# TensorE's branch between the expert paths put in front of the first gather, which goes half by half

**Profile.** One profiled execution on the slowest core, in us unless ns is written; L12 is line 12 of the kernel. 1 busy time (PEld: TensorE's weight loads), 2 busy tenths in 40 slices (PEclk: granted clock), 3 DMA queues, 4 the chain that ended last, 5 costly groups with the idle time before them and its releaser, 6 DMA issues.

```text
span 1422.0 us, 20723 instructions
## 1 busy us (share of the span) xinstructions
PE 1386.1 (97%) x8122; PEld 1175.6 (83%) x8122; DVE 1133.2 (80%) x1285; ACT 785.8 (55%) x856; POOL 6.8 (0%) x9
## 2 busy tenths in 40 slices
PE   5998999999999999999999999999999999999999
PEld 4987898998897878788788888887887787888887
DVE  3799997878798778989989898998887667666564
ACT  1655443335463747767777778666675433544442
POOL 0000000000000000000000000000000000000000
PEclk9999999999999999999999999999999999999999
DMA  9976698987554547999999999965454335456643
GB/s 355 346 289 221 224 352 325 325 293 252 167 176 139 174 177 267 349 350 308 341 345 320 338 354 337 332 230 178 148 182 147 116 124 173 135 162 210 195 163 111
DMA packets 200464, 345.84 MB, mean 243 GB/s; under 512 B 10592, under 2 KB 89024, under 8 KB 196288
## 3 DMA queue, kind: packets, MB, share of 16 engines
q1 hardware_dynamic: 193392, 338.71, 69.4%
q10 hardware_dynamic: 6992, 6.02, 1.4%
HBM read 343.66 MB, written 1.05 MB: 242 GB/s over the span
## 4 chain that ended last, share of the span: by engine, by line
PE 77%; DVE 12%; issue 4%; ACT 3%; DMA 2%; SPq 1%; DVEq 0%; ACTq 0%
PE ps L1480 20%; PE ps L1481 19%; PE ps L1482 19%; PE ps L1548 5%; DVE wlo L2426 4%; PE ps L1550 3%; ACT whi L694 2%; PE ps L2039 1%; DMA Z<-in_ada_w 1%; PE ps L1585 1%; PE ps L2282 1%; DVE Z L2886 1%; PE ps L2322 1%; DMA raw<-in_h_w_in 1%; PE ps L1526 1%
## 5 line engine op out<-in xcount | busy, mean ns | idle before, releaser
L2426 DVE TENSOR_TENSOR wlo<-raw,whi 128x2048 fp32r<-128x2048 f32 (+2 forms) x195 | 425.2, 2191 | 79.6 <-ACT whi L694 72.7
L694 ACT ACTIVATE whi<-raw 128x2048 fp32r<-128x2048 f32 (+2 forms) x195 | 357.7, 1836 | 226.8 <-PE ps L1482 188.5
L1480 PE MATMUL ps<-whi,AHL 128*128 128x512 f32 (+1 forms) x816 | 321.1, 394 | 6.3 <-DVE wlo L2426 3.4
L1482 PE MATMUL ps<-whi,AHL 128*128 128x512 f32 (+1 forms) x816 | 312.1, 383 | 0.0
L1481 PE MATMUL ps<-wlo,AHL 128*128 128x512 f32 (+1 forms) x816 | 312.1, 382 | 0.0
L1480 PEld LDWEIGHTS ps<-whi,AHL 128*128 128x128 f32 x816 | 153.6, 188 | 45.2 <-DVE wlo L2426 11.2
L1482 PEld LDWEIGHTS ps<-whi,AHL 128*128 128x128 f32 x816 | 153.6, 188 | 28.2
L1481 PEld LDWEIGHTS ps<-wlo,AHL 128*128 128x128 f32 x816 | 153.7, 188 | 24.8
L1480 PE MATMUL ps<-whi,HH 128*128 128x512 f32 x432 | 171.6, 397 | 1.1 <-DVE HL L3478 0.6
L1482 PE MATMUL ps<-whi,HL 128*128 128x512 f32 x432 | 168.4, 390 | 0.0
L1481 PE MATMUL ps<-wlo,HH 128*128 128x512 f32 x432 | 168.4, 390 | 0.0
(11 more groups left out here) (416 smaller groups left out, 1908.5 us busy)
## 6 DMA issues: line engine op xcount, KB each, us to landing
raw<-in_w_in SPq DMA_DIRECT2D x26, 1024.0 KB, 5.2
raw<-in_ada_w SPq DMA_DIRECT2D x25, 1024.0 KB, 6.5
raw<-in_moe_w_up SPq DMA_DIRECT2D x24, 1024.0 KB, 7.0
raw<-in_h_w_in SPq DMA_DIRECT2D x16, 1024.0 KB, 6.0
raw<-in_moe_w_gate SPq DMA_DIRECT2D x16, 1024.0 KB, 7.4
raw<-in_moe_w_down SPq DMA_DIRECT2D x16, 1024.0 KB, 6.7
acc<-in_moe_w_down SPq DMA_DIRECT2D x16, 1024.0 KB, 7.6
Z<-in_ada_w SPq DMA_DIRECT2D x14, 1024.0 KB, 7.7
```

The source lines that it names most:

```text
L694: act.activation(whi[:, h, 0:n], w.at[s][:, 0:n], ACT.Copy).then_inc(w_hi, 1)
L1480: pe.matmul(o, sh, mh, start=first, stop=False)
L1482: return pe.matmul(o, sl, mh, start=False, stop=last)
L2426: dve.tensor_tensor(wlo[:, h, 0:n], w.at[s][:, 0:n], whi[:, h, 0:n].bitcast(fp), ALU.subtract)\
```

**Old kernel.**

- time, median of 3 (lowest to highest): 1421.56 us (1421.46 to 1421.6)
- profiled execution: time / span: 1423.83 us / 1422.0 us
- TensorE matmul busy (share of the span): 1386.1 us (97%)
- TensorE weight load busy: 1175.6 us (83%)
- VectorE busy: 1133.2 us (80%)
- ScalarE busy: 785.8 us (55%)
- mean DMA rate: 243 GB/s
- mean granted clock of TensorE: 0.998

**Computes.**

```python
def moe_swiglu(h, router_w, wg, wu, wd):
    ...
    t = h.reshape(bsz * s, d)
    logits = (t @ router_w).astype(jnp.float32)
    top_logits, top_idx = lax.top_k(logits, TOP_K)
    top_w = jax.nn.softmax(top_logits, axis=-1)
    gates = jnp.einsum('tk,tke->te', top_w, jax.nn.one_hot(top_idx, N_EXPERTS, dtype=jnp.float32)).astype(h.dtype)
    y = jnp.zeros_like(t)
    for e in range(N_EXPERTS):
        y = y + gates[:, e:e + 1] * swiglu(t, wg[e], wu[e], wd[e])
    return y.reshape(bsz, s, d)
```

**Patch.** TensorE reads the flag and branches behind one keep-busy product in place of four. The first gather becomes a function that stands as the first thing in each path, and does the high and low parts of the first input half before it begins the second half. The waits for `chosen` and `t_high` move with it, and the wait for a free PSUM pair is written out as a constant.

```diff
--- before.py
+++ after.py
@@ -2172,30 +2172,32 @@
             for i in range(TT):
                 ins = pe.matmul(ps[:, logit_bank, 16:24], onesb[:, :], choiceb[:, i, :], start=i == 0, stop=i == TT - 1)
             ins.then_inc(small_mm, 1)
-            keep_busy(w, 4)
+            keep_busy(w, 1)
             pe.wait_ge(crowd_set, 1)
             crowd = pe.value_load(crowded[0:1, 0:1], min_val=0, max_val=1)
-            pe.wait_ge(pick_set, 1)
-            pe.wait_ge(t_split, TT)
             gather_banks = []
             for q in range(2):
-                gather_banks.append(pair(w))
-                for k in range(4):
-                    o = ps[:, gather_banks[q] + k // 2, SEQ * (k % 2):SEQ * (k % 2) + SEQ]
-                    for i in range(TT):
-                        pe.matmul(o, t_high[:, i, 512 * q + 128 * k:512 * q + 128 * (k + 1)], chosen[:, i, :],
-                                  start=k % 2 == 0 and i == 0, stop=False, skip_group_check=True)
-            for q in range(2):
-                for i in range(TT):
-                    if q == 0:
-                        pe.wait_ge(tile_low, i + 1)
-                    for k in range(4):
-                        o = ps[:, gather_banks[q] + k // 2, SEQ * (k % 2):SEQ * (k % 2) + SEQ]
-                        ins = pe.matmul(o, t_low[:, i, 512 * q + 128 * k:512 * q + 128 * (k + 1)], chosen[:, i, :],
-                                        start=False, stop=i == TT - 1, skip_group_check=True)
-                ins.then_inc(e_gather, 1)
+                _, bank = w.next_pair()
+                gather_banks.append(bank)
             w.next_pair()
             assert w.pair == PAIR_MOE
+
+            def first_gather():
+
+                pe.wait_ge(pick_set, 1)
+                pe.wait_ge(t_split, TT)
+                for q in range(2):
+                    pe.wait_ge(ps_free, PAIR_MOE - 6 + q)
+                    for part in (t_high, t_low):
+                        for i in range(TT):
+                            if q == 0 and part is t_low:
+                                pe.wait_ge(tile_low, i + 1)
+                            for k in range(4):
+                                o = ps[:, gather_banks[q] + k // 2, SEQ * (k % 2):SEQ * (k % 2) + SEQ]
+                                ins = pe.matmul(o, part[:, i, 512 * q + 128 * k:512 * q + 128 * (k + 1)], chosen[:, i, :],
+                                                start=part is t_high and k % 2 == 0 and i == 0,
+                                                stop=part is t_low and i == TT - 1, skip_group_check=True)
+                    ins.then_inc(e_gather, 1)
 
             def experts(tiles):
                 with pe.Fori(0, N_EXPERTS - 1) as e:
@@ -2203,8 +2205,10 @@
                 expert(w.after_groups(N_EXPERTS - 1, E_PAIRS), N_EXPERTS - 1, tiles, True)
 
             with pe.If(crowd > 0):
+                first_gather()
                 experts(TT)
             with pe.Else():
+                first_gather()
                 with pe.Fori(0, N_EXPERTS // 2 - 1) as e:
                     two_experts(w.after_groups(2 * e, E_PAIRS_2 // 2), e)
                 two_experts(w.after_groups(N_EXPERTS - 2, E_PAIRS_2 // 2), N_EXPERTS // 2 - 1, True)
```

**Outcome.** The edit hardly moved the run time (+0.15%).

| | before | changed |
|---|---|---|
| time, median | 1421.64 us (20 runs) | 1423.71 us (20 runs) |
| ratio to before, 95% interval | | 1.0015 (1.0009 to 1.0021) |
| profiled execution: time / span | 1423.83 us / 1422.0 us | 1423.51 us / 1421.7 us |
| TensorE matmul busy | 1386.1 us | 1383.6 us |
| mean granted clock | 0.998 | 0.996 |

One of the changed kernel's executions took 3511.3 us and is left out of the comparison.

A forecast was written before the change was run, and what follows sets the result against it. TensorE was taken as the bound; units would start at 529.1 + 3.7 (gather) + 0.4 (transposes) + 1.7 (low clock) = 534.9 against 536.4 before, gaining 1.5 us: 1420.3 us, range 1418.7 to 1422.0.

The forecast's parts named there:

- the gain would be near 3 us: Whole change: size of the gain if no low clock followed the gap, bounded by the eviction chain of ACT and DVE.
- What bounds the stretch: Before the place transposes: TensorE bounds, and its 2.73 us standstill is the branch, not the DVE semaphore the trace names.
- The branch's price: Branch ahead of the gather: costs 2.5 us if its first 1.6 us were gather draining, otherwise all 4.09 us.
- The favourable figure of 2.5 us: Branch without the draining of the gather: costs 2.5 us, so the gather starts at 529.1 in place of 527.40.
- the predicted gain: Start of the expert units: 534.9 after against 536.4 before, 1.5 us gained; nothing with the long branch.
- the low-clock term: Behind the gap moved ahead of the gather: clock at 0.53 over 3.6 us, 1.7 us lost, as before.
- The forecast's own way to the slower side: Branch costs its full 4.09 us and the longer gap doubles the low-clock stretch, 1.8 us more: 1423.4 us; slower 0.05.
- the copies of ScalarE and VectorE stay hidden: Behind the gather: ACT and DVE need 0.99 and 1.3 us for the first half, hidden behind the second.
- the forecast's reason why the gain should last: After the gather: ScalarE's conversions wait on TensorE, so most of the 1.5 us gain should last.

**Why the prediction was wrong.**

**The main cause.** The change left TensorE bare for 4.40 us in front of the gather where it had stood still for 2.73 us behind it, and in the profiled execution the granted clock stood at 1.2 GHz for twice as long: 6.8 us, from about 526.9 to 533.7 us, against 3.4 us, from about 535.8 to 539.2, before. The work it fell on was the gather, which the first expert product and the next conversion wait for. The gather took 6.56 us. With seven more keep-busy products in the gap, and nothing else changed, the clock stayed at 2.4 GHz, the gather took 3.91 us, and the kernel fell from 1423.71 to 1421.51 us, the time of before. Some of the gap was the change's own doing: three of the four keep-busy products were cut, about 1.3 us by the 1.97 us of the four and the 0.68 us of the one; no run kept the four. The Trainium skill, "TensorE: Matmul & The Clock Gate", Part 1, states these two clock levels and that the recent activity of the array decides between them; by that rule the added products should hold the clock up through the branch, and the traces agree (1.0 over the gather with them, 0.54 without).

**What the clock does not explain.** The forecast said that with no low clock the gain would be near 3 us. The kernel with the gap filled had none and gained nothing (1421.51 us, against 1421.48 for the kernel before beside it). The branch on the path and the waits for copies and conversions, below, used up that gain.

**What bounds the stretch: right.** The forecast took the 2.73 us in front of the place transposes for the branch and not for the semaphore that the trace names. With the branch moved ahead, the transposes follow the gather with no gap, and with the path that runs placed right behind the branch, the branch took 0.09 us and the gap was 1.62 us, so most of the gap is the branch.

**The branch's price: within its bounds, but not the figure used.** The forecast had 2.5 us if the rest was the draining of the gather, 4.1 us if not. It took 3.36 us, and just as long with eight products queued ahead. So the gather began 4.4 us behind the flag (the start of the load of `crowded`), where it had begun 1.6 us behind it (527.40 - 525.8). The favourable figure of 2.5 us, on which the predicted gain stood, had it begin 3.3 us behind the flag: 1.1 us too early. Of that, 0.86 us is the branch; the rest lies in the steps around it. The forecast had the load through 0.8 us after its start, where its row gives 0.49 us, and the branch entered the sequencer 0.9 us after it (524.1 - 523.2).

**The step that failed: the low-clock term.** The forecast expected the low clock, but at its size in the kernel before, 3.6 us at 0.53 for 1.7 us lost, although it had the gap growing to 3.6 us (it was 4.40). In the trace of the changed kernel the low stretch lasted 6.8 us, and the gather alone lost 6.56 - 3.91 = 2.65 us, 0.95 us more than the term. (With the same branch and gap but the old order of the gather, one trace had 3.4 us of low clock, in an execution 1.3 us under its kernel's median.) The forecast's own way to the slower side, 1423.4 us with a chance of 0.05, had two conditions. One came true, the doubled low stretch. The other, the full 4.09 us for the branch, did not, and the waits that made up for it stood nowhere in the forecast: that 1423.4 lies so near to 1423.71 is in part luck. Still, 0.05 was little for it, with the gap itself growing.

**A term that was missing.** The forecast said that the copies of ScalarE and VectorE stay hidden. They do for the first expert product, but the next weight conversion stands behind the copy of the second half on ScalarE. It began 13.5 us behind the flag in place of 8.2 (536.73 - 523.2, 533.97 - 525.8), and TensorE waited 1.14 us for it at 541.42. With the clock held up that wait was still 0.66 us, and the first expert product waited 0.25 us for the copies. So the forecast's reason why the gain should last, that ScalarE's conversions wait on TensorE, did not hold here either: TensorE waited for a conversion.

**The sum as measured.** The gather began 2.8 us later behind the flag and took 2.4 us longer (6.56 against 4.2), and the gap of 2.7 us behind it was gone: the first expert product came 2.4 us later (11.3 against 8.9). The kernel before then lost 1.7 us to its own low stretch, which the changed one did not. The new wait adds 1.14 us: 2.4 - 1.7 + 1.1 = 1.8 us, and the traces stand 2.3 us apart at the end of the first pass of the loop over pairs of experts. For the rest, 0.5 us, the trace shows only an idle stretch of 0.37 us in the weight loads at 547.1, also for low parts; how much of it that explains stays open. From the forecast gain of 1.5 us to the 2.3 us lost it is 3.8 us: 1.1 from the branch, 0.95 from the low clock, 0.2 from a gather of 3.91 us and not 3.7, and 1.6 from the waits and the rest.

**The order of the gather** was not what cost the 2 us: alone it gave 1421.57 us, and the moved branch with the old order gave 1423.68 us.

**What to carry to other kernels.**

A gap that is moved is not the same gap: ask how long the array is bare in the new place and what runs right behind it, and give the low stretch of the clock behind a longer gap a range that reaches up to double the old one. If a branch has to stand on the path, give the array filling products that last nearly as long as the branch, or put the likely path right behind it. The second way moves the jump to the end of that path: here it came back there as 2.17 us of idle time and a low stretch of the clock, and both ways gave the time of before (1421.51 and 1421.47 us). Whether the jump is cheaper where time is to spare, no run shows. Copies that release the next conversions must be followed one step further than the first product that needs them.

**What the runs showed of the hardware.**

- A compare-and-branch of TensorE's sequencer over the body of the other path took 3361 ns in three traces, with one or eight products queued ahead of it, the jump over the other body at the end of the path 3327 ns, and the branch 4093 and 4597 ns where the gather was queued ahead of it; these two ended some 2.3 to 2.5 us behind the last gather product. Why they are longer stays open. Falling through to the body right behind it, the branch took 93 ns, and backwards in the loop at most 246 ns, so a jump is not dear as such; no run varied its distance alone. The Trainium skill, "Runtime: NRT & Kernel Launch", Instruction fetch mechanics, says that a taken branch to a target outside the sequencer's present pages stalls until the page is fetched; the 93 ns against 3361 ns agree with it.
- The clock can fall while the array is still idle, so that the work behind the gap pays from its first product (changed kernel), or over a microsecond behind the end of the gap (kernel before: the gap ends at 534.33, the clock falls in the stretch from 535.40).
- A gap of 1.35 to 1.62 us left the clock at 1.0 in both kernels that had one; gaps of 2.17, 2.59 and 2.73 us brought about 3.4 us of low clock each. A gap of 4.40 us brought 6.8 us, one of 4.37 us 3.4 us: the length of the gap alone does not set how long the clock stays low.
